# Emptying the three sum banks of a seven-product matrix multiplication earlier, and putting its upper blocks together first

### What does this kernel compute?

```python
m = rms_norm(h, mlp_pre_gain[l])
z = jnp.square(jax.nn.relu(jnp.einsum("bsd,df->bsf", m, w_up[l])))   # 2048 -> 8192
z = jnp.einsum("bsf,fd->bsd", z, w_down[l])                          # 8192 -> 2048
h = h + rms_norm(z, mlp_post_gain[l])
# then, in the second block: hdn = rmsnorm(h, norm_a[i]); proj = hdn @ w_in_a[i]
```

### Which lines change?

- Parts 0, 1 and 2 of `seven` are emptied at another place in the lists of DVE (and of ACT in the first chunk): part 2 right after the low half of the job's own last unit, parts 0 and 1 two units later. Before, they stood after the low halves of units four and six places further on (`freed` of the unit before the one that ends them).
- The sums of weights of the job's first pair are made one unit ahead of it in DVE's list, not four.
- In the last chunk the two blocks of token half 0 are combined first, five steps on DVE in the middle of the job's list, ahead of the low halves of the last `down` job. The two steps of the lower blocks, and the squares and scalings of half 1, come later, between the steps of the norm. `outer_sum` stands in another piece of the rows for it.
- SP issues two more loads ahead of its wait for the last chunk's low halves.

```diff
@@ -336,7 +336,7 @@
                 if job in seven:
                     if r not in mix_buffer:
                         mix_buffer[r] = len(mix_buffer) % 2
-                        mix_ahead_of[n - len(PAIR_ORDER)] = r
+                        mix_ahead_of[n - (len(PAIR_ORDER) if n > job.at else 1)] = r
                     read_from.setdefault(r + 1, n)
                     if kind == CORNER:
                         read_until[r + 1] = n
@@ -377,7 +377,7 @@
         for i, job in enumerate(group_jobs):
             job.freed = [(product, ("grp", i))]
         total = len(units)
-        outer_sum = wide_rows[:, 0, PIECES[0]]
+        outer_sum = wide_rows[:, 1, PIECES[1]]
         inner_sum = wide_rows[:, 0, PIECES[1]]
         cross_sum = wide_rows[:, 1, PIECES[0]]
 
@@ -445,8 +445,9 @@
             part_banks = (2 * job.pair, 2 * job.pair + 1, 2 * (1 - job.pair))
             return tuple(zip(part_banks, (outer_sum, cross_sum, inner_sum)))
 
-        def parts_ended_by(job, n):
-            return {(INNER, 2 * job.pairs - 2): (2,), (OUTER, 2 * job.pairs - 2): (0, 1)}.get(job.kinds[n - job.at], ())
+        def parts_emptied_with(job, n):
+            inner, outer = job.last - 3, job.last - 2
+            return {job.last - SPLIT_SLOTS: ((2, inner),), job.last - SPLIT_SLOTS + 2: ((0, outer), (1, outer))}.get(n, ())
 
         def source_of(n):
             kind, r = units[n]
@@ -535,7 +536,7 @@
             for dst, src in ((rope[:, :, :], t["c_rope"]), (masks[:, :, :], t["c_masks"]),
                              (counts[:, :, :], t["c_counts"])):
                 e.dma_start(dst, src).then_inc(*const_ready.inc("consts", by=16))
-            loads(seven[-1].last + 4)
+            loads(seven[-1].last + 6)
             e.wait_ge(*low_done.at(seven[-1].last))
             load_row(0, "mlp_post", t["mlp_post_gain"][0])
             loads(down[-1][-1].last)
@@ -1218,21 +1219,22 @@
             def take_seven(s):
                 job = seven[s]
                 for n in range(job.at, job.last + 1):
-                    for part in parts_ended_by(job, n) if s == 0 else ():
-                        bank, dst = sums_of_seven(job)[part]
-                        e.wait_ge(*unit_used.at(n))
-                        e.activation(dst, banks[:, bank, :], ACT.Copy).then_inc(*kept.inc((job.id, part)))
                     freed(n)
                     if n == job.at + 3:
                         split_sums(s, len(up[s]) - 1)
+                    for part, ended in parts_emptied_with(job, n) if s == 0 else ():
+                        bank, dst = sums_of_seven(job)[part]
+                        e.wait_ge(*unit_used.at(ended))
+                        e.activation(dst, banks[:, bank, :], ACT.Copy).then_inc(*kept.inc((job.id, part)))
                 if s == SUPERS - 1:
                     e.wait_ge(*unit_used.at(job.last))
                     e.wait_ge(*x_low.at(("z_sums", s, len(up[s]) - 1)))
                     e.activation(value[:, 0, :], aux[:, 1, :], ACT.Copy).then_inc(*kept.inc("second product"))
                     e.wait_ge(*inv_square_made.at(1))
-                    for half, c in ((1, 1), (0, 1), (1, 0), (0, 0)):
-                        e.wait_ge(*combined.at((half, c)))
-                        square_down(c, half)
+
+            def square_combined(half, c):
+                e.wait_ge(*combined.at((half, c)))
+                square_down(c, half)
 
             highs(after + 6)
             for s in range(SUPERS):
@@ -1256,8 +1258,12 @@
                         take_down(s, c, 1)
             s = SUPERS - 1
             after = down[s][0].at + SPLIT_SLOTS
+            square_combined(0, 1)
+            square_combined(0, 0)
             take_down(s, 2, 0)
             take_down(s, 3, 0)
+            square_combined(1, 1)
+            square_combined(1, 0)
             highs(after)
             sums_of_squares("pool", 0)
             highs(after + 1)
@@ -1831,40 +1837,40 @@
                 add_down(s, c, half)
                 scale_down(s, c, half)
 
-            def combine_seven(job):
-                c22 = wide_rows[:, 1, PIECES[1]]
+            def combine_upper(job):
+                upper_left = wide_rows[:, 0, PIECES[0]]
                 e.wait_ge(*unit_used.at(job.last))
                 e.wait_ge(*taken.at((job.id, 2)))
                 e.tensor_tensor(inner_sum, inner_sum, aux[:, 0, :], ALU.add).then_inc(*combined.inc("first"))
                 e.wait_ge(*combined.at("first"))
                 e.wait_ge(*taken.at((job.id, 1)))
                 e.tensor_tensor(cross_sum, cross_sum, inner_sum, ALU.add).then_inc(*combined.inc("second"))
+                e.wait_ge(*combined.at("second"))
                 e.tensor_tensor(inner_sum, inner_sum, outer_sum, ALU.add).then_inc(*combined.inc("third"))
-                e.wait_ge(*combined.at("second"))
-                e.tensor_tensor(c22, cross_sum, outer_sum, ALU.add).then_inc(*combined.inc((1, 1)))
                 e.wait_ge(*combined.at("third"))
                 e.tensor_tensor(inner_sum, inner_sum, aux[:, 2, :], ALU.add).then_inc(*combined.inc((0, 1)))
+                e.wait_ge(*kept.at("second product"))
+                e.tensor_tensor(upper_left, aux[:, 0, :], value[:, 0, :], ALU.add).then_inc(*combined.inc((0, 0)))
+
+            def combine_lower():
+                e.tensor_tensor(outer_sum, cross_sum, outer_sum, ALU.add).then_inc(*combined.inc((1, 1)))
+                e.wait_ge(*combined.at((1, 1)))
                 e.tensor_tensor(cross_sum, cross_sum, aux[:, 3, :], ALU.subtract).then_inc(*combined.inc((1, 0)))
-                e.wait_ge(*kept.at("second product"))
-                e.wait_ge(*combined.at((1, 1)))
-                e.tensor_tensor(outer_sum, aux[:, 0, :], value[:, 0, :], ALU.add).then_inc(*combined.inc((0, 0)))
 
             def take_seven(s):
                 job = seven[s]
                 for n in range(job.at, job.last + 1):
-                    for part in parts_ended_by(job, n) if s else ():
+                    freed(n)
+                    if n == job.at + 3:
+                        split_sums(s, len(up[s]) - 1)
+                    for part, ended in parts_emptied_with(job, n) if s else ():
                         bank, dst = sums_of_seven(job)[part]
-                        e.wait_ge(*unit_used.at(n))
+                        e.wait_ge(*unit_used.at(ended))
                         signal_before, event = seven[s - 1].freed[part]
                         e.wait_ge(*signal_before.at(event))
                         e.tensor_tensor(dst, dst, banks[:, bank, :], ALU.add).then_inc(*taken.inc((job.id, part)))
-                    freed(n)
-                    if n == job.at + 3:
-                        split_sums(s, len(up[s]) - 1)
-                if s == SUPERS - 1:
-                    combine_seven(job)
-                    for half, c in ((1, 1), (0, 1), (1, 0), (0, 0)):
-                        scale_down(s, c, half)
+                    if s == SUPERS - 1 and n == job.last - 4:
+                        combine_upper(job)
 
             def units_after_up(s, c, job):
                 for n in range(job.at, job.last + 1):
@@ -1904,14 +1910,19 @@
                         take_down(s, c, 1)
             s = SUPERS - 1
             after = down[s][0].at + SPLIT_SLOTS
-            take_down(s, 2, 0)
-            take_down(s, 3, 0)
+            add_down(s, 2, 0)
+            for c in range(3):
+                scale_down(s, c, 0)
+            add_down(s, 3, 0)
+            combine_lower()
+            scale_down(s, 3, 0)
             e.wait_ge(*product.at(("down", 0, 3)))
-            add_normed("pool", 0, ("down", 0, 3), lambda: None)
+            add_normed("pool", 0, ("down", 0, 3), lambda: scale_down(s, 0, 1))
             lows(after)
             mean_squares("pool", 0, ("pool", 0, 3))
             add_down(s, 2, 1)
             scale_rows("pool", 0, 1, "norm_a")
+            scale_down(s, 1, 1)
             scale_down(s, 2, 1)
             turned_piece("pool", 0, 0)
             add_down(s, 3, 1)
```

### Where does the old version spend its time?

One profiled execution on the slowest core, in us unless ns is written; L12 is line 12 of the kernel. 1 busy time (PEld: TensorE's weight loads), 2 busy tenths in 40 slices (PEclk: granted clock), 3 DMA queues, 4 the chain that ended last, 5 costly groups with the idle time before them and its releaser, 6 DMA issues.

```text
span 2047.0 us, 28555 instructions
## 1 busy us (share of the span) xinstructions
PE 1993.6 (97%) x11269; PEld 1741.9 (85%) x11269; DVE 1563.1 (76%) x1952; ACT 1078.8 (53%) x1485; POOL 105.9 (5%) x151
## 2 busy tenths in 40 slices
PE   8999999899999999999989999999999999999998
PEld 7999988787878787787868889888888888888887
DVE  7999976869687787968787766566577888888764
ACT  6767564655454554545455455456444445454543
POOL 0000002101111020101100000000000000000000
PEclk9999999999999999999999999999999999999999
DMA  8655573475665647566456555657656454545572
GB/s 292 187 184 167 179 254 119 149 243 179 202 205 158 223 134 227 182 201 205 153 175 219 183 187 192 197 162 249 190 182 196 152 167 143 178 152 177 174 263 86
DMA packets 305638, 382.19 MB, mean 187 GB/s; under 512 B 11673, under 2 KB 237241, under 8 KB 303968
## 3 DMA queue, kind: packets, MB, share of 16 engines
q1 hardware_dynamic: 305360, 380.30, 58.4%
q10 hardware_dynamic: 144, 0.07, 0.0%
HBM read 376.12 MB, written 4.19 MB: 186 GB/s over the span
## 4 chain that ended last, share of the span: by engine, by line
PE 88%; DVE 8%; issue 2%; ACT 1%; DMA 1%; POOL 0%; ACTq 0%; POOLq 0%; DVEq 0%; SPq 0%
PE job_banks L629 32%; PE job_banks L632 16%; PE job_banks L715 8%; PE job_banks L716 8%; PE job_banks L717 8%; DVE weights_low L1509 5%; PE job_banks L601 3%; PE job_banks L600 3%; PE job_banks L602 3%; PE aux_banks L920 2%; PE aux_banks L777 1%; DVE scratch L1490 1%; ACT weights_high L991 0%; DVE scratch L1493 0%; PE aux_banks L601 0%
## 5 line engine op out<-in xcount | busy, mean ns | idle before, releaser
L1509 DVE TENSOR_TENSOR weights_low<-raw_weights,weights_high 128x1024 fp32r<-128x1024 f32 (+1 forms) x696 | 817.4, 1199 | 319.4 <-ACT weights_high L991 317.6
L991 ACT ACTIVATE weights_high<-raw_weights 128x1024 fp32r<-128x1024 f32 (+1 forms) x696 | 708.2, 1036 | 489.9 <-PE job_banks L632 202.1
L629 PE MATMUL job_banks<-act_a,weights_high 128*128 128x512 f32 (+1 forms) x2000 | 591.7, 382 | 5.1 <-DVE value L1526 3.5
L632 PEld LDWEIGHTS job_banks<-act_a,weights_low 128*128 128x128 f32 x1880 | 348.8, 189 | 76.2
L632 PE MATMUL job_banks<-act_a,weights_low 128*128 128x256 f32 (+1 forms) x1880 | 369.5, 278 | 0.0
L629 PE MATMUL job_banks<-act_b,weights_high 128*128 128x512 f32 x1024 | 326.9, 400 | 0.0
L629 PEld LDWEIGHTS job_banks<-act_a,weights_high 128*128 128x128 f32 x2000 | 304.0, 190 | 6.9 <-DVE weights_low L1509 3.7
L632 PEld LDWEIGHTS job_banks<-act_b,weights_low 128*128 128x128 f32 x1024 | 192.3, 188 | 45.2
L715 PE MATMUL job_banks<-weights_high,act_b 128*128 128x512 f32 x480 | 189.9, 396 | 19.6 <-DVE wide_rows L1860 19.6
L632 PE MATMUL job_banks<-act_b,weights_low 128*128 128x256 f32 x1024 | 201.6, 278 | 0.0
L716 PE MATMUL job_banks<-weights_low,act_b 128*128 128x512 f32 x480 | 187.9, 391 | 0.0
(11 more groups left out here) (190 smaller groups left out, 2461.1 us busy)
## 6 DMA issues: line engine op xcount, KB each, us to landing
raw_weights<-in_w_up SPq DMA_DIRECT2D x128, 512.0 KB, 5.9
raw_weights<-in_w_down SPq DMA_DIRECT2D x128, 512.0 KB, 4.7
raw_weights<-in_w_in_b SPq DMA_DIRECT2D x128, 512.0 KB, 4.2
raw_weights<-in_w_in SPq DMA_DIRECT2D x80, 512.0 KB, 3.6
raw_weights<-in_w_in_a SPq DMA_DIRECT2D x64, 512.0 KB, 5.1
raw_weights<-in_w_out SPq DMA_DIRECT2D x32, 512.0 KB, 5.2
raw_weights<-in_w_out_a SPq DMA_DIRECT2D x32, 512.0 KB, 3.9
raw_weights<-in_w_v SPq DMA_DIRECT2D x32, 512.0 KB, 4.3
```

The lines of the kernel that those rows point to most:

```text
L629: made = e.matmul(o_both, wh[:, k, f * P:(f + 1) * P], rhs, start=opens, stop=False)
L632: made = e.matmul(o[:, 0, low_toks], wl[:, k, f * P:(f + 1) * P], x[:, first + kt, 0, low_toks], start=False, stop=kt == job.tiles - 1)
L991: e.activation(high[:, s, 0:width], source_of(n), ACT.Copy).then_inc(*high_done.inc(n))
L1509: e.tensor_tensor(low[:, s, 0:width], source_of(n), high[:, s, 0:width].bitcast(F32), ALU.subtract).then_inc(*low_done.inc(n))
```

### How fast was the old version?

| | |
|---|---|
| time, median of 3 runs (us) | 2048.16 (2047.18 to 2052.77) |
| profiled execution, its own time (us) | 2049.03 |
| its span (us) | 2047.0 |
| PE busy (us) | 1993.6 (97%) |
| DVE busy (us) | 1563.1 (76%) |
| ACT busy (us) | 1078.8 (53%) |
| mean granted TensorE clock | 0.994 |

### Did it help?

Change in run time: -1.2%.

The changed kernel takes 2024.66 us (median; 2024.4 to 2025.16), the kernel before 2047.67 us beside it: ratio 0.9883, 95% interval 0.9866 to 0.9900, so 23.0 us faster.

The account below looks back on a forecast made before the run. PE was taken to bound the kernel almost everywhere, so the gain is its idle time removed: 14.4 us in six chunks plus 5.6 us in the last, 20 us, giving 2028 us, between 2019 and 2037.

Parts of the forecast that it names:

- Six chunks: Chunks where PE waits 2.8 us for part 2's bank at the first `down` job: 2.4 us gained in each, 14.4 us.
- The sums: First pair's sums of weights, moved where DVE has no spare time: may bring its list back by up to a microsecond.
- The last chunk: Last chunk: the 2.8 us wait goes, the path to the first norm shortens, the clock recovers; put at 5.6 us.
- 2.8 us off the path to the norm: Last chunk: two combining steps and two scalings of some 0.7 us leave the path to the first norm.
- 2 us from the clock: Last chunk, behind the norm: a shorter PE pause than 5.9 us avoids some low clock, returning about 2 us.
- 2 us of a new wait: Last chunk: five upper steps ahead of the last `down` job's low halves may make PE wait 2 us.
- The forecast's strongest way to a slower kernel: DVE lacks time, PE waits as long behind the addition, blocked first and last lists add 7 us: 2055 us; slower 0.04.

### Why was the prediction right, and where its terms were off?

The main cause of the 23.0 us is the place of the additions in DVE's list. DVE works through its list in order, and it added the three block sums only behind low halves of weights that PE did not need yet; so PE stood 2.8 us in seven of the eight chunks for the PSUM bank of the first one, 19.6 us in all. With the additions alone moved, those waits are gone and the kernel takes 2027.43 us beside 2047.67 us, 20.2 us less; with them moved back in six chunks of the changed kernel, six waits, 16.7 us, return and it takes 2049.48 us. The change as a whole takes 2024.66 us. The forecast was 20 us, 2028 us, for this reason, and the range of 2019 to 2037 us holds the result.

**Six chunks, forecast 14.4 us.** The mechanism was right and the term too small. It left 0.4 us of each 2.8 us wait standing, because the first pair's sums of weights, made later in DVE's list, were expected to cost DVE time there. Nothing is left of the waits: PE does not stop at these places, and put back in the changed kernel the six waits measured 16.7 us. The clock adds to that: in the profile of the kernel before, behind the first of these waits, the window from 506 to 516 us was granted 0.83 of the clock, 1.7 us lost in 10 us; after the change no such window stands there.

**The sums, forecast as a cost of up to a microsecond a chunk.** This step was wrong in sign and place. The sums act in the first chunk, for which the forecast had no such term. There DVE stood 6.41 us for weights with three low halves behind it, and stands 2.33 us after the change; PE's two waits of 3.5 and 4.9 us become one of 6.4 us. With the early sums alone put back the changed kernel took 2026.53 us, 1.9 us more; adding the later sums to the kernel that had only the additions moved took it from 2027.43 to 2024.94 us, 2.5 us less.

**The last chunk, forecast 5.6 us.** This holds two things. The wait of 2.8 us at the first `down` job went. The reordering behind it (the blocks of token half 0 combined first), forecast as 2.8 us off the path to the norm and 2 us from the clock against 2 us of a new wait, gave nothing: with the old last chunk and the rest of the change the kernel took 2024.94 us beside 2024.66 us. The mis-sized term is the new wait, of PE for the low halves of the last `down` job. It was put at 2 us and measured 5.5 us, with the clock at 0.50 in the five microseconds from 1025 to 1030 us, so the 2 us from the clock did not come either. Its size comes from one combining step that waits 2.72 us for a copy by ACT, which itself stands behind high halves of late weights. With that step alone moved behind the low halves, PE's wait was 2.1 us, the clock from 1020 to 1030 us was 1.00 and the kernel took 2019.52 us, 5.1 us less. The Trainium skill (PSUM — Partial Sum Buffer, section "Engine vs sequencer instructions") says that the queues of VectorE and ScalarE are strictly first in, first out; the trace agrees, since the two low halves whose high halves were done by 1018.4 us started only at 1024.81 us, behind the step for which DVE stood idle.

**The forecast's strongest way to a slower kernel, 2055 us,** needed PE to wait just as long for the low half behind the addition in DVE's list, and lists held up by moved steps (ACT's in the first chunk, DVE's in the last) to cost 7 us more. The first did not come: the longest wait for a low half at a first `down` job was 0.15 us, in the last chunk. The second came only in the last chunk, where it used up the gain of the reordering.

The sum came out near the measurement partly because the errors offset each other: the first chunk and the six middle ones gave more than forecast, the last chunk less, about 3 us in place of 5.6.

### What carries over to other kernels?

When an engine works ahead through a list in order, put what frees a buffer in front of the work that is not needed yet; the cost of a wrong place is read as one long run of prepared work ahead of the instruction that releases the waiting engine. Before a block of steps moves ahead of such work, ask of each single step what it waits for: four of five steps here waited for nothing and held PE up only by their own length (the 2.1 us that stayed), and the fifth waited on another engine's list and on late loads behind it. A reordering that removes one pause should be checked for the pause that it makes, since here both were followed by a lower clock (0.60 and 0.50 in five microseconds).

### What did the runs show of the hardware?

Like waits cost unlike amounts. In its profiled execution the kernel before has the same wait of 2.8 us seven times; behind the one that ends at 506 us the windows show

```profile
506.00:516.00 10.00, 9.58 (x36) 7.77 (x37) 8.53 (x9) 5.30 (x5) 0.00 (x0) 0.83 1.08 362
```

and behind the next one, from 591 to 680 us with its wait at 596 us, it was granted 1.00:

```profile
591.00:680.00 89.00, 86.20 (x439) 72.70 (x438) 71.01 (x76) 45.77 (x52) 11.45 (x16) 1.00 0.60 189
```

A window of 0.83 is a mean of stretches at 1.0 (2.4 GHz) and at 0.5 (1.2 GHz). The Trainium skill (TensorE: Matmul & The Clock Gate, section "Part 1: The HAM clock gate (the "warmup" mystery)") says that the clock gate has only these two levels. It also says that what the gate does is not tied to the kernel's own start, so that the same kernel fares differently from run to run. That would fit the scatter of the executions, but no run here shows its cause.

The executions scatter with the clock. The kernels with the additions late took 2046.97 to 2052.82 us (the kernel before, 13 executions) and 2044.26 to 2052.5 us (the additions late in six chunks); in both the fastest had a mean granted clock of 0.995 and the slowest 0.991. The changed kernel, without these waits, took 2024.4 to 2025.16 us at 0.995 and 0.996. Why one execution of a kernel is granted more than another is not shown.
